# Spectral stage of a hybrid diffusion layer on eight cores: own-token columns from the fourth spectrum on, edge rows early, the inverse in two halves

## The edit

Five things move; no arithmetic is added or taken away.

1. The transfer of `x_own` goes from ACT's queue to SP's, third behind `dft` and two filter halves. The first two columns' weights are issued behind the third filter half, ahead of `idft`, `last_one` and the edge rows' transfers.
2. VectorE scales `x_own` not ahead of the first spectrum but behind the first `k` (i = 1); ACT shifts it behind the third spectrum's copy (n = 2).
3. Columns: none at the second and third spectrum, two at the fourth (n = 3), one at each from there, five behind the last (before: one from the second on, four behind the last).
4. The edge rows' two operations stand behind the second `k` (i = 2) instead of at the end.
5. The inverse runs in two halves, real frequencies with the correction, then imaginary ones, with `q` outside and `f` inside.

```diff
         def columns_after(n):
-            return range(n, len(columns)) if n == len(work) - 1 else range(0)
+            return range(n - 1, len(columns)) if n == len(work) - 1 else range(0)
         def columns_between(n):
-            return range(max(n - 1, 0), n)
+            return range(max(n - 2 - (n == 3), 0), n - 1) if n > 2 else range(0)
...
         def _(sp):
             sp.dma_start(dft[:, :, :, :], d["dft"]).then_inc(dft_in, 16)
-            for i in range(3):
+            for i in range(2):
                 sp.dma_start(kc[:, i, :, :], d["kc"][i].rearrange("s p c -> p s c")).then_inc(kc_in[i], 16)
+            sp.dma_start(x_own[:, :, :], d["xw"][:, :, ds(REACH_AT, NQ)].rearrange("k p t -> p k t")).then_inc(own_in, 16)
+            sp.dma_start(kc[:, 2, :, :], d["kc"][2].rearrange("s p c -> p s c")).then_inc(kc_in[2], 16)
+            for j in range(WQ):
+                load_columns(j)
             sp.dma_start(idft[:, :, :], d["idft"]).then_inc(const_in, 16)
...
-            for j in range(WQ):
-                load_columns(j)
...
-            pe.wait_ge(corr_step, 2)
             out = lambda q: sums[:, q // 2, q % 2, 0:LOCAL]
-            for f in range(FT):
-                if f == 0:
+            halves = (range(FT // 2), range(FT // 2, FT))
+            for half, at in enumerate(halves):
+                if half == 0:
                     pe.wait_ge(summed, 4 * BLOCKS - 2)
-                if f == FT // 2:
+                else:
                     pe.wait_ge(last_summed, 2)
                 for q in range(KH):
-                    nc.tensor.matmul(out(q), total[:, f, ds(P * q, P)], idft[:, f, :], start=(f == 0), stop=False)
-                    if f == FT - 1:
-                        nc.tensor.matmul(out(q), corr[:, ds(P * q, P)], last_one[:, :], start=False, stop=True).then_inc(inv_mm, 1)
+                    for f in at:
+                        last = nc.tensor.matmul(out(q), total[:, f, ds(P * q, P)], idft[:, f, :], start=(f == 0), stop=(f == FT - 1))
+                    if half:
+                        last.then_inc(inv_mm, 1)
+                    else:
+                        if q == 0:
+                            pe.wait_ge(corr_step, 2)
+                        nc.tensor.matmul(out(q), corr[:, ds(P * q, P)], last_one[:, :], start=False, stop=False)
...
             act.dma_start(pick[:, :, :], d["pick"][:, 0:2, :]).then_inc(pick_in, 16)
-            act.dma_start(x_own[:, :, :], d["xw"][:, :, ds(REACH_AT, NQ)].rearrange("k p t -> p k t")).then_inc(own_in, 16)
...
-                if n == 0:
+                if n == 2:
                     act.wait_ge(cols, 3)
...
-            dve.wait_ge(own_in, 16)
-            dve.wait_ge(spread, 1)
-            dve.wait_ge(cols, 3)
-            for k in range(KD):
-                nc.vector.scalar_tensor_tensor(x_own[:, k, :], x_own[:, k, :], col[:, 0, k:k + 1], own[:, QB - 1, 0:NQ], ALU.mult, ALU.mult
-                                               ).then_inc(own_scaled, 1)
             spectrum(0, spec_d[:, 0, :, :])
...
+                if i == 1:
+                    dve.wait_ge(own_in, 16)
+                    dve.wait_ge(spread, 1)
+                    dve.wait_ge(cols, 3)
+                    for k in range(KD):
+                        nc.vector.scalar_tensor_tensor(x_own[:, k, :], x_own[:, k, :], col[:, 0, k:k + 1], own[:, QB - 1, 0:NQ], ALU.mult, ALU.mult
+                                                       ).then_inc(own_scaled, 1)
+                if i == 2:
+                    dve.wait_ge(ends_in, 32 * BLOCKS)
+                    tt(ends[:, 0, :], ends[:, 0, :], ends[:, 1, :], ALU.add).then_inc(corr_step, 1)
+                    dve.wait_ge(corr_step, 1)
+                    dve.wait_ge(firsts_out, 1)
+                    tt(corr[:, :], corr[:, :], ends[:, 0, :], ALU.mult).then_inc(corr_step, 1)
                 spectrum(made["block", BLOCKS - i] - 1, us)
...
-            dve.wait_ge(ends_in, 32 * BLOCKS)
-            tt(ends[:, 0, :], ends[:, 0, :], ends[:, 1, :], ALU.add).then_inc(corr_step, 1)
-            dve.wait_ge(corr_step, 1)
-            dve.wait_ge(firsts_out, 1)
-            tt(corr[:, :], corr[:, :], ends[:, 0, :], ALU.mult).then_inc(corr_step, 1)
```

More of the change, by code:

```diff
@@ L920, in _, with load_columns @@
         def _(sp):
+            def load_columns(j):
+                kind, m = columns[j]
+                if j >= WQ:
+                    sp.wait_ge(own_mm, j - WQ + 1)
+                sp.dma_start(w_own[:, j % WQ, :, :], d["w_in"][(X00 if kind == "x0" else GATE0) + m]).then_inc(w_own_in[j % WQ], 16)
             sp.dma_start(dft[:, :, :, :], d["dft"]).then_inc(dft_in, 16)
-            for i in range(3):
+            for i in range(2):
                 sp.dma_start(kc[:, i, :, :], d["kc"][i].rearrange("s p c -> p s c")).then_inc(kc_in[i], 16)
+            sp.dma_start(x_own[:, :, :], d["xw"][:, :, ds(REACH_AT, NQ)].rearrange("k p t -> p k t")).then_inc(own_in, 16)
+            sp.dma_start(kc[:, 2, :, :], d["kc"][2].rearrange("s p c -> p s c")).then_inc(kc_in[2], 16)
+            for j in range(WQ):
+                load_columns(j)
             sp.dma_start(idft[:, :, :], d["idft"]).then_inc(const_in, 16)
```

## The program it belongs to

```python
def long_conv(u, k_circ, skip):
    L = u.shape[1]
    uf = u.astype(jnp.float32)
    spec = jnp.fft.rfft(uf, n=2 * L, axis=1) * jnp.fft.rfft(k_circ, axis=0)[None]
    y = jnp.fft.irfft(spec, n=2 * L, axis=1)[:, :L]
    return (y + uf * skip.astype(jnp.float32)).astype(u.dtype)

def hyena_branch(hy, conv_w, conv_b, k_circ, skip):
    x0, x1, v = jnp.split(dwconv(hy, conv_w, conv_b), HYENA_ORDER + 1, axis=-1)
    return x0 * long_conv(x1 * v, k_circ, skip)

def merge_branches(y_na, y_hy, gate_logits, w_o_na, w_o_hy, w_out):
    g_na, g_hy = jnp.split(jax.nn.sigmoid(gate_logits), N_BRANCHES, axis=-1)
    return (g_na * (y_na @ w_o_na) + g_hy * (y_hy @ w_o_hy)) @ w_out
...
    h = modulate(rmsnorm(x, norm_mix_pre[layer]), sh_mix, sc_mix)
    q, k, v, hy, gl = split_proj(h @ w_in_l + b_in_l)
```

## The kernel as it stood

| what | value |
|---|---|
| median of 3 runs | 1097.05 us (1095.08 to 1103.11) |
| the profiled execution | 1101.96 us |
| its span, core 7, the slowest | 1100.2 us |
| spans of the eight cores | 1077.4 to 1100.2 us |
| PE, PEld busy | 916.9 us (83%), 732.0 us (67%) |
| DVE, ACT, POOL busy | 733.0 us (67%), 412.9 us (38%), 470.6 us (43%) |
| the spectral stage in the span | 345.2 to about 521.2 us |

### One profiled run, no edit

How to read it: one execution, slowest core, us unless ns; L and a number is a source line. 1 busy time by engine, 2 the same in 40 slices (tenths; PEclk the granted TensorE clock), 3 DMA queues, 4 the chain that set the end, 5 groups by cost and what they waited for, 6 DMA issues and landing times. The chain is left out here.

```text
span 1100.2 us, 13233 instructions; the slowest of 8 cores (1077.4 to 1100.2 us)
## 1 busy us (share of the span) xinstructions
PE 916.9 (83%) x5014; PEld 732.0 (67%) x5014; DVE 733.0 (67%) x1004; ACT 412.9 (38%) x677; POOL 470.6 (43%) x243
## 2 busy tenths in 40 slices
PE   5876578999995899987697996699678499997995
PEld 1122256888883666665597995378578389997995
DVE  5675676868763599996686777567572558987003
ACT  0366653433311332210432104135433366665332
POOL 0056745203000067783123203423365459887682
PEclk9996678999997999998799997589898799999898
DMA  6934570300003433120947774012453146665461
GB/s 169 283 133 132 186 202 1 77 1 1 1 1 102 144 115 115 57 77 20 289 129 205 204 224 123 21 55 76 122 166 96 58 129 181 187 176 171 136 188 42
DMA packets 54664, 131.87 MB, mean 120 GB/s; under 512 B 6269, under 2 KB 12037, under 8 KB 54535
## 3 DMA queue, kind: packets, MB, share of 16 engines
q1 hardware_dynamic: 48551, 118.15, 36.7%
q10 hardware_dynamic: 6050, 12.87, 3.9%
HBM read 122.48 MB, written 5.77 MB: 117 GB/s over the span
## 5 line engine op out<-in xcount | busy, mean ns | idle before, releaser
L1192 POOL TENSOR_TENSOR ring_w_lo<-ring_w_raw,ring_w_hi 128x1024 fp32r<-128x1024 f32 x80 | 194.2, 2437 | 83.3 <-ACT ring_w_hi L1187 83.0
L1187 ACT ACTIVATE ring_w_hi<-ring_w_raw 128x1024 fp32r<-128x1024 f32 x80 | 84.4, 1057 | 83.9 <-DMA ring_w_raw<-in_w_up 38.5
L134 PE MATMUL up_acc<-ffn_hi,ring_w_hi 128*128 128x258 f32 x352 | 100.9, 287 | 8.1 <-DVE ffn_lo L2172 5.6
L134 PE MATMUL hyin_acc<-hyin_act_hi,hyin_w_hi 128*128 128x512 f32 x256 | 103.4, 404 | 4.1 <-DVE hyin_act_lo L739 2.8
L135 PE MATMUL hyin_acc<-hyin_act_lo,hyin_w_hi 128*128 128x512 f32 x256 | 101.3, 396 | 0.0
L136 PE MATMUL hyin_acc<-hyin_act_hi,hyin_w_lo 128*128 128x512 f32 x256 | 101.3, 396 | 0.0
L136 PE MATMUL up_acc<-ffn_hi,ring_w_lo 128*128 128x258 f32 x352 | 100.6, 286 | 0.0
L135 PE MATMUL up_acc<-ffn_lo,ring_w_hi 128*128 128x258 f32 x352 | 100.1, 284 | 0.0
L975 PE MATMUL hy_own<-hy_x_own,hy_w_own 128*128 128x260 f32 x320 | 75.1, 390 | 3.0 <-ACT hy_x_own L1053 2.9
L293 POOL TENSOR_TENSOR filt_ksum<-filt_ksum,filt_kabs 128x512 f32<-128x512 f32 x32 | 43.9, 1371 | 78.4 <-ACT filt_kabs L436 77.1
L975 PEld LDWEIGHTS hy_own<-hy_x_own,hy_w_own 128*128 128x128 f32 x320 | 61.7, 194 | 21.0 <-issue 7.7
(11 more groups left out here) (394 smaller groups left out, 2572.1 us busy)
## 6 DMA issues: line engine op xcount, KB each, us to landing
ring_w_raw<-in_w_up SPq DMA_DIRECT2D x44, 512.0 KB, 3.6
loc_wm_and_sum<-in_w_mod SPq DMA_DIRECT2D x64, 256.0 KB, 4.4
ring_w_raw<-in_w_down SPq DMA_DIRECT2D x22, 512.0 KB, 3.7
hy_w_own<-in_w_in SPq DMA_DIRECT2D x20, 512.0 KB, 3.9
filt_wm<-in_w_mod SPq DMA_DIRECT2D x8, 1024.0 KB, 15.6
ring_w_raw<-in_w_merge SPq DMA_DIRECT2D x14, 512.0 KB, 3.8
hy_kc<-scratch_kc SPq DMA_DIRECT2D x9, 512.0 KB, 4.7
att_bias<-in_rpb SPq DMA_DIRECT2D x16, 288.0 KB, 2.9
```

Source lines behind the costliest of these rows:

```text
L134: nc.tensor.matmul(out, w_hi, x_hi, start=first, stop=False)
L1187: self.nc.scalar.activation(self.hi[:, slot, :, :], self.raw[:, slot, :, :] if there is None else there, ACT.Copy).then_inc(self.hi_done, 1)
L1192: self.nc.gpsimd.tensor_tensor(self.lo[:, slot, :, :], self.raw[:, slot, :, :] if there is None else there, self.hi[:, slot, :, :].bitcast ...
```

## Expected

The stage was taken as bound by transfers at its start, VectorE in its middle and a chain at its end. 3.0 us of lead plus 3.0 at the end, 6.0 from the 1097.05 median, gave 1091.0 us, range 1086 to 1098.

## Measured

The edit saved 0.83% of the run time.

| | before | changed |
|---|---|---|
| median | 1097.37 us | 1091.62 us |
| ratio to before | | 0.9917, 95% interval 0.9894 to 0.994 |
| a second measurement, the run r1_changed | 1096.37 us | 1091.02 us, ratio 0.9955, 0.9933 to 0.9976 |

The account below looks back on a forecast made before the run.

Parts of the forecast that it names:

- The bounds: Stage's three limits: start waits for transfers, middle is VectorE's (15.96 us busy of 16), end is a chain into the inverse.
- Start of the queue, 1.7: Stage start: with `x_own` third on SP's queue, the first spectrum starts 1.7 us sooner, bounds 0 and 2.1.
- First spectra: Behind the first spectrum: VectorE's pairs and `k` run until 366.95, scalings until 370.25; column 2's predecessors end 9 us ahead.
- The third column: PE waits 4.4 us for weights issued behind a filter half, plus 1.6 for a lower clock, leaving 3.0 us of lead.
- Middle, 0: Middle of the stage: same order and lengths, VectorE full, so the lead is kept; change 0.
- edge pair hidden: Edge rows' two operations ahead of the second block spectrum cost nothing, since VectorE waits there; 1.4 were column 2 in time.
- End, 3.0: End of the stage: inverse starts 1.3 us sooner and runs 1.7 shorter; only 1.3 in all if the clock falls.
- The 1.3 us: End: with the edge pair gone from behind GpSimd's sums, the inverse starts at 507.3 instead of 508.63.
- The 1.7 for the clock: Inverse: PE's gap is only 1 us, so it starts at full clock and takes 10.2 us instead of 11.9.
- Halves instead of frequencies change nothing else: Inverse: running it in halves has no other effect; imaginary sums end at 504.92, before the real ones.
- Sum, 6.0: Whole kernel: 3.0 us of lead plus 3.0 at the end make 6.0 us, giving 1091.0.
- the clock doesn't come back: Slower rival: the 0.50 clock behind column 2 lasts; over 24 us the kernel takes 1101.5; chance 0.06.

Follow-up runs that it names:

- columns first: Changed kernel with SP issuing each place's column weights ahead of the wait for the filter half's spectrum: 1085.05 us, ratio 0.9905.
- the order alone: Changed kernel with the transfer of `x_own` back on ACT's queue: 1091.07 us, ratio 0.9961.
- the run with twelve: Changed kernel with eight more matmuls of 8 rows of weights in the inverse, two behind each correction, sums unread: stage 180.6 us.

## Looking back

### Why the prediction was right, and where not

- *The bounds.* Start, VectorE's middle and the end's chain, each as read: in every run the last product's lead is that of the second block spectrum, to 0.1 us (r1_changed 3.5, columns first 8.0).
- *Start of the queue, 1.7.* Mis-sized: 1.1 in r1_changed, and 0.6 between the order alone and the changed kernel. Less of the way was `x_own`'s than the 0.51 MB taken for it: from 345.0 to 352.8 ScalarE's queue (q10: packets, MB, share) moved 0.42 MB, 0.13 of it `pick`. The 0.29 left are 1.0 us at the same 298 GB/s.

```profile
q10 hardware_dynamic: 420, 0.42, 23.5%
```

- *First spectra.* The chain held: scalings 21.6 us behind the first transfer on core 0, forecast 21.8.
- *The third column.* The wait was there, 3.0 to 4.7 us by core, 3.5 in the mean, for 4.4 forecast, the weights named as releaser: the load landed 4.3 to 4.7 us behind its issue on seven cores, not 5.5. The clock behind it cost 1.6 (5.26 against 3.67) as charged on core 0, and up to 2.7 on others. The run without it shows its whole price, 4.5 us of lead (149.7 to 145.2).
- *Middle, 0; edge pair hidden.* Both right, and the pair is hidden only by the third column's wait, as the runs without that wait and in the old kernel show.
- *End, 3.0.* The 1.3 us are there (9.5 to 8.1). The 1.7 for the clock came on 12 of 16 cores of the two profiles: in r1_changed the five need 12.0 us from the inverse's start to the next phase, where the mean before is 14.4. The step that failed is "Halves instead of frequencies change nothing else": they put the 8-row corrections into the inverse's first half, and on four of the sixteen cores the clock fell there for 13 us, 6.5 us a core. The mean of r1_changed's eight is therefore 14.5, and nothing of the 1.7 is left in it.
- *Sum, 6.0.* The stage gained 4.8 in the mean: 3.5 of lead and 1.4 at the inverse's start. That the lead is not below its 3.0 is luck: the start gave 0.6 less than forecast, but the third column's wait also took 0.9 less.
- *Rivals.* The slower one, "the clock doesn't come back", was real but in the inverse instead of behind the third column, and on some cores only.

### What to carry to other kernels

When an order is moved on the consuming engine, follow the queue that feeds it too: here a load whose buffer was free stood behind a wait for something later, and exchanging the two steps doubled the gain (0.9955 to 0.9905; the stage 4.8 and 11.7 us shorter). A transfer that lands sooner gained little here (1.2 us of the stage) while the next one that PE wants from the same queue landed as late as before. Small matmuls that are ready early belong into a gap ahead of the dense ones, not between them.

### What the runs showed of the hardware that was not expected

PE's granted clock fell to 0.50, and stayed there, while PE was busy without a break: 13.2 us with four matmuls of 8 rows of weights between those of 128 (7 cores of 40), 18.0 us in the window of the run with twelve, and on all eight cores 17 to 19 us of inverse behind a gap of 5.1 us. Behind a gap as long but with the same matmuls at the end it was back within the inverse. There they brought the clock down on two of sixteen cores, for the last 0.7 to 0.8 us; together ahead of the dense ones on none of eight.

VectorE's four scalings of `u_own` took 3.22 us beside GpSimd's last sum (1.13 alone, in the kernel before), without delaying that sum (3.20 as before):

```profile
498.97 3.22 DVE L1124 TENSOR_SCALAR u_own<-u_own,vec 128x258 f32<-128x258 f32 x4
```
